# Five places for the experts' up-projection weights, another order of their loads, and the relative-bias products one group later

### What is the reference?

```python
def t5_bucket(rel): ...                                    # 32 buckets of key position minus query position

def diff_attention(q, k, v, lam, rel_bias):
    ...
    bucket = t5_bucket(k_pos[None, :] - q_pos[:, None])
    bias = rel_bias[bucket].astype(jnp.float32).transpose(2, 0, 1)
    logits = jnp.einsum('bhcqd,bhckd->bhcqk', q_blk, kt).astype(jnp.float32)
    p = jax.nn.softmax(logits + bias[None, :, None], axis=-1)
    ...

def swiglu(h, w_gate, w_up, w_down):
    return (jax.nn.silu(h @ w_gate) * (h @ w_up)) @ w_down # 1024 -> 2816 -> 1024

def moe_swiglu(h, w_router, w_gate, w_up, w_down):
    logits = (h @ w_router).astype(jnp.float32)
    top_val, top_idx = lax.top_k(logits, 2)
    weights = jax.nn.softmax(top_val, axis=-1)
    gates = jnp.sum(jax.nn.one_hot(top_idx, 8) * weights[..., None], axis=-2)
    out = jnp.zeros_like(h)
    for e in range(8):
        out = out + gates[..., e:e + 1] * swiglu(h, w_gate[e], w_up[e], w_down[e])
    return out
```

### Which lines change?

The up ring gets a fifth place in another part of the arena, and a table says which place each of the 11 pieces takes; the waits are worked out from that table. The sync engine issues the experts' loads in another order, and piece 4 of the first expert is loaded with pieces 0 and 1. The bias products move from after projection group 2 to after group 3. The buffer for the rows gathered at the end moves out of the way of the fifth place.

```diff
-        2: [("f_sine", 2, 0), ("turn", 0, 0), ("bias", 0, 0)],
-        3: [("f_out", 0, 0)],
+        2: [("f_sine", 2, 0), ("turn", 0, 0)],
+        3: [("bias", 0, 0), ("f_out", 0, 0)],
...
+UP = RING + 1
+SLOT = [0, 1, 2, 3, 4, 0, 1, 2, 3, 4, 2]
+TURN = [SLOT[:c].count(SLOT[c]) for c in range(FFC)]
+UP_USES = [SLOT.count(r) for r in range(UP)]
+OUSTED = [max(p for p in range(c) if SLOT[p] == SLOT[c]) if TURN[c] else max(p for p in range(FFC) if SLOT[p] == SLOT[c])
+          for c in range(FFC)]
...
-        wslot = [view(CH * r, KT, 512) for r in range(RING)]
+        wslot = [view(CH * r, KT, 512) for r in range(RING)] + [view(W + 10752, KT, 512)]
...
-        taken = view(W + 10752, 2, TT, D)
+        taken = [[view(W + 4416, D), view(W + 5440, D)], [view(W + 14848, D), view(W + 18432, D)]]
...
-                if c >= RING:
-                    sp.wait_ge(sm["xh_ps"], i * WAVES + (more * WAVES + LAST[c - RING] + 1))
+                if TURN[c]:
+                    sp.wait_ge(sm["xh_ps"], i * WAVES + (more * WAVES + LAST[OUSTED[c]] + 1))
                 elif more:
-                    sp.wait_ge(sm["xh_ps"], i * WAVES + (LAST[PREV[c]] + 1))
-                sp.dma_start(wslot[c % RING].rearrange("p a b -> p (a b)"), a["wgu"][e * FFC + c])\
-                    .then_inc(landedw[c % RING], 16)
+                    sp.wait_ge(sm["xh_ps"], i * WAVES + (LAST[OUSTED[c]] + 1))
+                sp.dma_start(wslot[SLOT[c]].rearrange("p a b -> p (a b)"), a["wgu"][e * FFC + c])\
+                    .then_inc(landedw[SLOT[c]], 16)
...
-                for load, c in ((load_up, 4), (load_up, 5), (load_up, 6), (load_down, 4), (load_up, 7), (load_down, 5),
-                                (load_down, 6), (load_up, 8), (load_down, 7), (load_up, 9), (load_up, 10)):
+                for load, c in ((load_up, 5), (load_up, 6), (load_up, 7), (load_up, 8), (load_down, 4), (load_up, 9),
+                                (load_down, 5), (load_down, 6), (load_down, 7)):
                     load(i, e, c, more)
...
             for c in range(2):
                 load_up(0, 0, c)
+            load_up(0, 0, 4)
             load_down(0, 0, 0)
...
+                load_up(i, e, 0, 1)
+                load_up(i, e, 1, 1)
+                load_up(i, e0, 10)
+                load_down(i, e0, 8)
                 load_up(i, e, 3, 1)
-                load_down(i, e0, 8)
-                load_up(i, e, 0, 1)
                 load_down(i, e0, 9)
                 load_down(i, e0, 10)
-                load_up(i, e, 1, 1)
                 load_up(i, e, 2, 1)
+                load_up(i, e, 4, 1)
                 load_down(i, e, 3, 1)
                 for c in range(3):
                     load_down(i, e, c, 1)
                 middle(i, e, 1)
             e = sp.value_load(itab[0:1, bass.ds(last, 1)], min_val=0, max_val=EXPERTS - 1)
+            load_up(last, e, 10)
             for c in (8, 9, 10):
                 load_down(last, e, c)
```

More of the change, by code:

```diff
@@ L360, in model @@
                             for k in ("ffn", "s5"))
-        landedw = landed
+        landedw = landed + [ctx.enter_context(nc.semaphore("landed_up"))]
         landedd = landedf
@@ L890, in lone @@
                     c, b = LONE
-                    pe.wait_ge(landedw[c % RING], i * (16 * USES[c % RING]) + (earlier + 16 * (c // RING + 1)))
+                    pe.wait_ge(landedw[SLOT[c]], i * (16 * UP_USES[SLOT[c]]) + ((earlier if SLOT[c] < RING else 0) + 16 * (TURN[c] + 1)))
                     for k in range(KT):
                         g = k % 4
-                        ins = mm(bank[3][32 * g:32 * g + 32, :], hTe[:, k, TOK * b:TOK * b + TOK], wslot[c % RING][:, k, :],
+                        ins = mm(bank[3][32 * g:32 * g + 32, :], hTe[:, k, TOK * b:TOK * b + TOK], wslot[SLOT[c]][:, k, :],
                                  start=(k < 4), stop=(k >= 4), skip_group_check=True)
@@ L912, in wave @@
                             ins = mm(bank[w % 2][32 * j:32 * j + 32, :], hTe[:, k, TOK * b:TOK * b + TOK],
-                                     wslot[c % RING][:, k, :], start=(k == 0), stop=(k == KT - 1), skip_group_check=True)
+                                     wslot[SLOT[c]][:, k, :], start=(k == 0), stop=(k == KT - 1), skip_group_check=True)
                     ins.then_inc(sm["xh_ps"], 1)
@@ L2184, in rows_added @@
                     for n, gate in enumerate((30, 36)):
-                        link(v.scalar_tensor_tensor(x[:, t, :], taken[:, n, t, :], small[:, gate + t:gate + t + 1], x[:, t, :],
+                        link(v.scalar_tensor_tensor(x[:, t, :], taken[n][t], small[:, gate + t:gate + t + 1], x[:, t, :],
                                                     ALU.mult, ALU.add))
@@ L2294, in _ @@
                     at = ITEMS + 2 + 2 * n + t
-                    pool.indirect_dma_start(out=taken[:, n, t, :], out_offset=None, in_=table,
+                    pool.indirect_dma_start(out=taken[n][t], out_offset=None, in_=table,
                                             in_offset=bass.IndirectOffsetOnAxis(ap=itab[:, at:at + 1], axis=0))\
```

### What does the profiler show before the change?

The page is one execution under the profiler, slowest core; times in us unless marked ns, Lnnn a source line. Parts: engine busy times, 40 slices in busy tenths (PEclk is TensorE's granted clock), DMA queues, the critical chain, the costliest instruction groups (busy, mean ns, idle before and its releaser), DMA issues.

```text
span 2054.5 us, 28569 instructions
## 1 busy us (share of the span) xinstructions
PE 1970.8 (96%) x12004; PEld 1088.6 (53%) x12004; DVE 657.8 (32%) x1432; ACT 372.7 (18%) x776; POOL 115.3 (6%) x98
## 2 busy tenths in 40 slices
PE   7999999999998999999999988999999999999998
PEld 5677775667774866777765544232323233232322
DVE  3254112345212474343439953010101010101112
ACT  3312102213102222233330012010101010101001
POOL 0000000000000000000006620000000000000000
PEclk9999999999999999999999988999999999999999
DMA  8245565335466222734321225989898989898984
GB/s 318 82 164 189 220 267 227 123 127 200 195 280 257 82 82 100 289 123 185 123 103 79 86 103 199 368 358 366 350 364 344 361 353 375 337 378 341 391 352 180
DMA packets 44037, 483.98 MB, mean 236 GB/s; under 512 B 5108, under 2 KB 6772, under 8 KB 10328
## 3 DMA queue, kind: packets, MB, share of 16 engines
q1 hardware_dynamic: 39136, 471.73, 57.9%
q10 hardware_dynamic: 4248, 9.07, 1.3%
q0 software_dynamic: 576, 2.10, 0.3%
HBM read 479.07 MB, written 10.10 MB: 238 GB/s over the span
## 4 chain that ended last, share of the span: by engine, by line
PE 83%; DMA 8%; DVE 6%; issue 1%; ACTq 1%; ACT 1%; SPq 0%; POOL 0%; DVEq 0%
PE bank L912 17%; PE bank L566 14%; PE bank L942 10%; PE bank L865 7%; DMA arena<-in_wgu 5%; PE bank L877 4%; PE bank L729 3%; PE bank L558 3%; PE bank L551 3%; PE bank L735 3%; PE bank L579 2%; PE bank L991 2%; PE bank L632 1%; DMA arena<-bias_rows 1%; PE bank L664 1%; PE bank L1086 1%
## 5 line engine op out<-in xcount | busy, mean ns | idle before, releaser
L912 PE MATMUL bank<-arena 128*32 128x512 f32 x4096 | 464.9, 600 | 19.9 <-DMA arena<-in_wgu 19.0
L566 PE MATMUL bank<-arena 128*128 128x256 f32 x1408 | 314.4, 382 | 0.0
L912 PEld LDWEIGHTS bank<-arena 128*32 128x32 f32 x4096 | 133.8, 111 | 332.4 <-issue 304.9
L566 PEld LDWEIGHTS bank<-arena 128*128 128x128 f32 x1408 | 265.9, 191 | 54.6 <-issue 19.4
L942 PE MATMUL bank<-arena 128*32 128x512 f32 x2112 | 238.2, 595 | 0.0
L2038 DVE TENSOR_TENSOR arena<-arena,bank 128x256 f32<-128x256 f32 x64 | 27.0, 422 | 591.2 <-ACT arena L1434 541.0
L865 PE MATMUL bank<-arena 128*128 128x256 f32 x704 | 153.7, 379 | 0.1
L865 PEld LDWEIGHTS bank<-arena 128*128 128x128 f32 x704 | 133.6, 190 | 21.8 <-issue 4.1
L942 PEld LDWEIGHTS bank<-arena 128*32 128x32 f32 x2112 | 62.9, 109 | 133.4 <-issue 132.7
L1434 ACT ACTIVATE arena<-bank 128x256 f32<-128x256 f32 x64 | 24.6, 385 | 546.7 <-PE bank L912 546.6
L2284 POOL TENSOR_TENSOR arena<-arena 128x512 f32<-128x512 f32 x64 | 81.3, 1270 | 293.1 <-DVE arena L2092 290.6
(11 more groups left out here) (435 smaller groups left out, 1924.7 us busy)
## 6 DMA issues: line engine op xcount, KB each, us to landing
arena<-in_wgu SPq DMA_DIRECT2D x88, 2048.0 KB, 10.9
arena<-in_w SPq DMA_DIRECT2D x46, 2048.0 KB, 8.1
arena<-in_wdn SPq DMA_DIRECT2D x88, 1024.0 KB, 8.0
arena<-in_modw SPq DMA_DIRECT2D x24, 2048.0 KB, 7.9
arena<-in_wf SPq DMA_DIRECT2D x11, 3072.0 KB, 10.4
arena<-in_flt_deltas ACTq DMA_DIRECT2D x2, 1024.0 KB, 11.6
slot_rows<-arena ACTq DMA_DIRECT2D x7, 192.0 KB, 3.3
cst<-in_consts SPq DMA_DIRECT2D x1, 1162.0 KB, 8.6
```

The source lines that it names most:

```text
L566: ins = mm(bank[b][:, j * S:(j + 1) * S], w[:, col:col + P], hT[:, k, :], start=(k == 0), stop=(k == KT - 1))
L912: ins = mm(bank[w % 2][32 * j:32 * j + 32, :], hTe[:, k, TOK * b:TOK * b + TOK], wslot[c % RING][:, k, :], start=(k == 0), stop=(k == KT - ...
```

### How fast was the old version?

| | before |
|---|---|
| time, median of 3 runs (lowest to highest) | 2057.82 us (2055.75 to 2058.72) |
| the profiled execution: its time, its span | 2056.35 us, 2054.5 us |
| TensorE matmul busy | 1970.8 us (96%) |
| VectorE, ScalarE, GpSimd busy | 657.8, 372.7, 115.3 us |
| mean granted TensorE clock, share of full speed | 0.98 |
| up loads of the experts: count, size, median from issue to landing | 88, 2048 KB, 10.9 us |
| down loads of the experts | 88, 1024 KB, 8.0 us |
| DMA rate, whole span; from 1300 to 1410 us | 236 GB/s; 362 GB/s |

### What was expected?

TensorE, busy 96% of the span, was taken to bound the kernel, so only its waits count: 18 us of weight waits plus 5 us net at the bias rows, 23 us, from 2057.8 to 2034.5 us, range 2028 to 2044.

### Did it help?

The kernel now needs 1.8% less time.

The changed kernel takes 2022.62 us (median of 4 runs, 2021.32 to 2022.96); the kernel before, with a fourth run, takes 2058.27. The ratio is 0.9824, 95% interval 0.9807 to 0.9841: 36 us faster (33 to 40), where 23 were forecast. The profiled execution took 2022.79 us with a span of 2020.9 us, 33.6 us less than the profiled one of before. The mean granted clock went from 0.980 to 0.985.

The account below looks back on a forecast made before the run.

Parts of the forecast that it names:

- The weight wait: Up-projection weights, once per expert ahead of wave 5: piece 8 issued some 30 us early removes about 18 of 19.0 us.
- The clock: Wave after the weight wait, 8.71 against 6.87 us: may give back another microsecond or two in some experts; not summed.
- The bias products: Wait for the skewed bias rows: with the projection group first, 6.0 us go, less about 1 us; net 5 us.
- the copies: Filter products now wait for the copies directly: about 1 us, taken off the 6.0 us gained on the bias rows.
- The rival, piece 10 late at wave 7: If piece 10's load took 20 us, 8 experts each lose over 4 us, 35 us in all, 2070 us; thought unlikely.

Follow-up runs that it names:

- The experts' part alone: Changed kernel with the bias products back behind projection group 2 (five places, new order, piece 4 loaded early), against the kernel before: 2031.59 us, ratio 0.9865.

### Why the direction was right and the size too small

**The main cause.** The up products of an expert run in eight groups, waves 0 to 7; wave 5 is the first to need piece 8 of the weights. Before, the load of piece 8 was issued only after the down loads that stood ahead of it in the one in-order issue queue, so TensorE stood idle for 1.8 to 2.7 us ahead of wave 5 of each expert, and after four of these eight idle stretches it ran the wave at a reduced clock. The new order issues the load when its place is free. The experts' part alone took the kernel from 2060 to 2032 us (ratio 0.9865, 0.9840 to 0.9889), 28 us. With the order of the loads changed alone, and still four places, it was 26 us (0.9875). The bias products moved alone brought 7.4 us, so the two parts make 35 of the 36 us.

**The weight wait, forecast at 18 us out of 19.0: right.** No wait for up weights is left after the change, where there were ten. The account of it, an up load stuck behind a down load, is borne out: with the order alone the waits fell from 19.0 to 2.7 us. With the five places alone, in the old order, 11.1 us of waits for up weights stayed, nearly all of them ahead of wave 2, since piece 4 then stood behind the down loads. The fifth place, with the order that it allows, is worth the last 3 us: 733.0 us from the first wave to the last without it, 730.0 with it. Two details were a little off. The forecast had piece 8 issued at 1402.55, which is the row of the down load ahead of it; its own load began at 1403.15. And it gave 30 us between the issue and the wave; from the end of wave 2, which frees the place, to wave 5 it is 25.5 us, which was enough.

**The clock, the step that failed.** The forecast saw one wave at 8.71 us instead of 6.87, said that the clock dip "may give back another microsecond or two in some experts", and left that out of its sum. It should have been summed over all the waves: the up products were busy 464.9 us before and 457.5 after, 7.4 us, as four of eight waves 5 took 8.71 to 8.77 us. In such a wave the granted clock was 0.81, a mean between its two levels, 1.2 and 2.4 GHz, with TensorE idle for 2.3 to 2.7 us just ahead. That the idle time is what does it, and not the landing weights or the DMA traffic, two runs show. With two small products put into the wait, no load was moved and in six of the eight experts wave 5 was still held back until its weights landed. Yet every slow wave went, the up products fell to 458.0 us, and the kernel was 4.1 us faster (ratio 0.9980, 0.9967 to 0.9993), although the filler and the wait left took 2.8 us more than the wait had. With four products the slow waves went too, but the filler outlasted the wait and the kernel became 4.5 us slower.

The Trainium skill, in its page TensorE: Matmul & The Clock Gate, section HAM oscillation, describes a kernel whose waits for DMA let the clock fall to the lower level again and again. This case agrees: slow waves stood behind waits for a load, and none of 8.7 us was left with either filler. The idle gaps that the Trainium skill warns of there are longer than those of this case; here 2.0 to 2.7 us were enough, and the measurement decides.

**The bias products, forecast at 5 us net: too small.** The mechanism of the wait held. In the profiled executions the experts started 6.5 us earlier, of which 1.6 us are again the clock: the four products took 5.41 us at a granted clock of 0.69 after the wait, and 3.81 at 1.00 without it. The forecast had the rows there when the projection group ended; they landed at 47.4 us instead of 45.9, and 0.5 us of wait was left. The 6.0 us of wait, less 0.5, less 0.7 for the copies, and the 1.6 make 6.4 us. With the bias move alone the kernel was 7.4 us faster (3.5 to 11.3). And the wait that was read, 6.0 us, was small: with the products in the old place five other executions showed 8.0, 8.1, 9.3, 10.0 and 10.0 us. In these TensorE reached the products at 36.8 to 38.7 us instead of 39.9, and the rows landed at 46.4 to 47.9 us. Since one execution with the products moved still waited 3.1 us, the gain of this part varies from run to run.

**The rival, piece 10 late at wave 7: did not happen.** It was priced at 35 us lost; no up product waits for a load after the change. It was near: in the second expert piece 10 was issued at 1410.43, landed at 1423.77, 13.3 us later, and wave 7 began at 1425.81, so 2 us were to spare.

**The sum.** By the two profiles 33.6 us: 18.6 of idle time ahead of the up products, 7.4 of slow waves, 6.5 ahead of the experts, and 1.1 us not assigned. The forecast had 18, 0 and 5. Of the 10.6 us by which it fell short of the profiles, the clock is 7.4 + 1.6 = 9.0. Its sum also has a slip of 0.3 us: 2057.8 less 23 is 2034.8, not 2034.5. The runs give some 2 us more than the profiles; longer bias waits or more slow waves in the other runs of the kernel before could make this up, but neither was shown.

### What carries over to other kernels?

A wait of the bounding engine can cost the wait and slower work behind it: read the slow blocks of work beside the fastest of their kind, and count the difference, over all of them, into the sum. Here that is four waves of some 1.9 us. Where instructions overlap, as the up products do (4096 of 600 ns in 464.9 us), the difference of the mean times the number is too much. Where one queue issues the loads of several rings, each blocking wait holds back all behind it, so sort the loads by when their places come free before adding places. A wait read from one execution is one sample; where it hangs on two independent arrivals, look for its spread.

### What did the runs show of the hardware that was not expected?

Idle stretches of nearly the same length did not have the same effect. In the kernel before, waits of 2.3 us were followed by a wave of 8.71 us at 1414.59 and by one of 7.07 us at 1709.37. The second wait and its wave by windows, at a granted clock of 1.00 throughout:

```profile
1706.90:1709.30 2.40, 0.19 (x4) 0.00 (x0) 0.00 (x0) 0.00 (x0) 0.00 (x0) 1.00 0.35 89
1709.40:1716.40 7.00, 7.00 (x65) 1.97 (x65) 0.00 (x0) 0.00 (x0) 0.00 (x0) 1.00 1.00 421
```

In the profiled execution of the kernel before four of eight waves 5 were slow; with the bias move alone it was six. There a wait of 2.0 us was followed by a slow wave, and one of 2.6 us was not. With the fifth place in the old order, no wait for weights was over 1.9 us, one idle stretch was 2.3 us, and no wave was slow. What decides it was not tried. The kernel before also varied more from run to run, 2052.11 to 2066.54 us over all its runs, where the changed kernel stayed between 2021.32 and 2022.96 in four; that the slow waves make this spread was not shown.
